# Input projection of a Hyena layer: a new order of splits, transposes and side loads at the end of each chunk

## The chip, the cores and the metric

The kernel runs on one core of a Trainium2 chip. The metric is the device time of one execution, in microseconds (us). The time before is the median of three runs.

## What is computed

The reference is one inference step of a two-layer backbone over 1024 latent and 256 context tokens, in float32. Layer 0 mixes tokens by a gated long convolution (Hyena), layer 1 by neighbourhood attention; a SwiGLU feed-forward follows each. The change lies in layer 0, in the input projection with what follows it directly:

```
m = silu(cvec) @ w + b                      # modulation rows, per layer, for c and c_ctx
hs = xs * (1.0 + sc1_s) + sh1_s             # modulated input (and hp for the context)
z = centred_conv3(u @ w_in, sconv_w, sconv_b)   # w_in: (1024, 3 * 1024)
x0, x1, v = jnp.split(z, 3, axis=-1)
y = bidir_long_conv(v * x1, k_fwd, k_bwd, bias) * x0
return y @ w_out
```

## The kernel before, in words

Channels lie on partitions, tokens along the free axis (1280 of them: 1024 latent, 256 context). Each fp32 product is made of three fp32r products: a number is split into a high and a low part, and `products` (L153) adds high x high, high x low and low x high in the chunks 512, 512 and 256 of tokens.

Weights come in entries of 128 x 1024. Entry c goes through two buffers, c % 2: SyncE loads it (`load_entry`, w_raw), ScalarE makes the high part (`split_hi`, L139), GpSimd the low part (`split_lo`, L145), TensorE uses it (eight k tiles, 72 matmuls, w_used counts finished entries). `load_entry` of entry c waits until entry c - 2 is split; `split_hi` of entry c waits for its load and until TensorE has finished entry c - 2.

The stage of the change makes the projection in 8 chunks of 128 channels, numbered by i (0 to 3) and cc (0, 1). A chunk has three roles, one entry each, numbered j = 3 cc + role within i. Role 0 gives x1, role 1 gives v and role 2 gives x0. TensorE writes role j to bank group ps_in j % 2. For every role ScalarE copies the bank to za or zb with a scale and a bias (L514, counted by z_ok), and VectorE adds the other two taps with four operations (L631 and L636; counted by conv). In role 1 VectorE then multiplies zb by za (s_ok, L641), and folds the product into its even and odd halves in za (L646 and L647; counted by fold). SyncE stores zb to HBM: s_d after role 1, x0_d after role 2 (in the trace of before the latter has the name x_d). The copy of role 2 to zb waits until s_d is stored.

The folded za is transposed, ten blocks of 128 x 128, in three groups named by `TR`: group r has blocks b0 to b1 and goes to a bank, pt (ps_tr) or pa (ps_ad), by `transposes(r)` on TensorE (L732). `high(i, cc, r)` on ScalarE (L488) copies the group out of its bank as the high part, `low(i, cc, r)` on VectorE (L603) makes the low part out of the bank and the high part. In the trace the high parts are a_hi and the low parts a_lo. The counters are tr, th_ok and tl_ok; three more for each chunk, and tr and tl_ok start at one.

Into the same stage is put work for later stages: 24 tiles of modulation rows. SyncE loads tile n to one of two buffers (`load_ada(n)`, L337, t_tail), and waits first until tile n - 2 has been used; VectorE reduces it against silu(c) for c and c_ctx (`ada_rows`, L615, two reductions for each tile).

The order on each engine is that of the code. There is no planner: each engine's loop over i, cc and role is written out, and waits on the counters tie them. Where the stage ends, a barrier of all engines stands before the next one.

Of the kernel before, what the change touches and what calls it, by code (L numbers as in the profile page):

```python
# [53 lines left out]
def hyena_natten_step(nc, t):  # L54
    ctx = ExitStack()
    with ctx:
# [134 lines left out]
        with stage() as st:  # L191
            ei = E_FILT
# [52 lines left out]

            block = st.enter_context(nc.Block())

            TR = ((0, 4, pt), (4, 8, pa), (8, 10, pt))
            ps_mlp = pg[1]

            def bank(s):
# [27 lines left out]
            @block.sync  # L279
            def _(sp):  # L280
                for dst, src in ((feats[:, :], t["feats"]), (w1[:, :], t["pe_w1"]), (w2[:, :], t["pe_w2"]),
                                 (fcol[:, :], t["fcol"])):
                    sp.dma_start(dst, src).then_inc(m_in, 16)
                for dst, src in ((cvec[:, :, :], t["cvec"]), (negt[:, :], t["negt"]), (par[:, :], t["par"]),
                                 (ident[:, :], t["ident"])):
                    sp.dma_start(dst, src).then_inc(c_in, 16)

                def load_gen(q):
                    sp.dma_start(w3[:, q % 2, :, :], t["pe_w3"][q, :, :, :]).then_inc(f_w[q % 2], 16)
                    sp.dma_start(dec[:, q % 2, :, :], t["dec"][q, :, :, :]).then_inc(f_w[q % 2], 16)  # L290

                def load_early(b):
                    sp.dma_start(adw[b // 4][:, 2 * (b % 4):2 * (b % 4) + 2, :],
                                 t["ada"][2 * b:2 * b + 2, :, :].rearrange("a p k -> p a k")).then_inc(ag_in[b], 16)

                def load_x(k):
                    sp.dma_start(xr[k // 4][:, k % 4, 1, :], t["x"][k, :, :]).then_inc(x_in[k], 16)

                load_gen(0)
                for b in range(4):  # L300
                    load_early(b)
                load_entry(sp, 0, wsrc(0))
                load_entry(sp, 1, wsrc(1))
                for b in range(4, 8):
                    load_early(b)
                load_gen(1)
                for j in range(2, 10):
                    load_entry(sp, j, wsrc(j)[:, 0:basis_width(j)], width=basis_width(j))
                for s in range(40):
                    q, j = s // 10, s % 10  # L310
                    if s in (2, 12):
                        sp.wait_ge(pe_k, 10 * q + 10)
                        sp.wait_ge(win_ok, 10 * q + 10)
                        load_gen(q + 2)
                    if s == 30:
                        sp.wait_ge(dft, 30)
                        for k in range(4):
                            load_x(k)
                    if 32 <= s <= 35:
                        sp.wait_ge(dft, s)  # L320
                        load_x(s - 28)
                    sp.wait_ge(spec_ev, 1 + s + 1)
                    a = j // 2
                    for side, tile in enumerate((a, 4 + (a ^ 1)) if j < 8 else (8, 9)):
                        sp.dma_start(spec[tile, :, j % 2, 256 * q:256 * q + 256], gout[:, s % 4, side, :]).then_inc(g_out[s % 4], 16)
                    if s == 20:
                        load_entry(sp, ei, wsrc(ei))
                        load_entry(sp, ei + 1, wsrc(ei + 1))
                for b in range(4):
                    sp.wait_ge(g_out[b], 320)  # L330

                sp.sem_inc(x0_out, 1)

                def load_ada(n):
                    if n >= 2:
                        sp.wait_ge(ad_ok, 2 * n - 2)
                    sp.dma_start(awr[n % 2], t["ada_t"][n, :, :].rearrange("p (a k) -> p a k", k=128)).then_inc(a_in[n % 2], 16)  # L337
                sp.wait_ge(dft, 40)
                sp.dma_start(cb[:, :, :], t["crow"]).then_inc(cb_in, 16)
                load_ada(0)  # L340
                load_ada(1)
                for i in range(4):
                    for cc in range(2):
                        for role in range(3):
                            j = 3 * cc + role
                            load_entry(sp, ei + 2 + j, wsrc(i * 6 + (ei + 2 + j)), i, 6)
                            if i < 3 and role == 0:
                                load_ada(8 * i + 4 * cc + 2)
                                load_ada(8 * i + 4 * cc + 3)
                            if role == 2:  # L350
                                sp.wait_ge(s_ok, i * 2 + (cc + 1))
                                sp.dma_start(s_d[i * 2 + cc, :, :], zb[:, :]).then_inc(s_out, 16)
                        sp.wait_ge(conv, 1 + i * 6 + (3 * cc + 3))
                        sp.dma_start(x0_d[i * 2 + cc, :, :], zb[:, :]).then_inc(x0_out, 16)
                        if 8 * i + 4 * cc + 4 < 24:
                            load_ada(8 * i + 4 * cc + 4)
                            load_ada(8 * i + 4 * cc + 5)
                sp.wait_ge(s_out, 128)
                sp.wait_ge(x0_out, 1 + 128)
# [44 lines left out]
            def _(act):  # L404
# [61 lines left out]
                for s in range(40):  # L466
                    q, j = s // 10, s % 10
# [26 lines left out]
                for i in range(4):  # L494
                    for cc in range(2):
                        for role in range(3):
                            j = 3 * cc + role
                            if role == 2:
                                high(i, cc, 0)
                                high(i, cc, 1)  # L500
                            split_hi(act, ei + 2 + j, i, 6)
                            act.wait_ge(w_used, i * 6 + (ei + j + 1))
                            if role == 0:
                                act.wait_ge(tr, 1 + i * 6 + 3 * cc)
                                dst = za
                            elif role == 1:
                                act.wait_ge(x0_out, 1 + i * 32 + 16 * cc)
                                dst = zb
                            else:
                                act.wait_ge(s_out, i * 32 + (16 * cc + 16))  # L510
                                act.wait_ge(fold, i * 2 + (cc + 1))
                                dst = zb
                            tile = conv_p[:, i * 6 + j:i * 6 + j + 1, :]
                            act.activation(dst[:, :], pg[j % 2][:, 0:TOK], ACT.Identity,  # L514
                                           scale=tile[:, 0, 1:2], bias=tile[:, 0, 3:4]).then_inc(z_ok, 1)
                        high(i, cc, 2)

            @block.vector
            def _(dve):
# [99 lines left out]
                for i in range(4):  # L619
                    for cc in range(2):  # L620
                        for role in range(3):
                            j = 3 * cc + role
                            if role == 2:
                                low(i, cc, 0)
                                low(i, cc, 1)
                            z, src = (za, zb, zb)[role], pg[j % 2]
                            w = conv_p[:, i * 6 + j:i * 6 + j + 1, :]
                            dve.wait_ge(z_ok, i * 6 + (j + 1))
# [10 lines left out]
                            if role == 1:  # L639
# [6 lines left out]
                                    dve.tensor_tensor(za[:, p0:p0 + h], zb[:, p0:p0 + h], back, ALU.add)  # L646
                                    ins = dve.tensor_tensor(za[:, p0 + h:p1], zb[:, p0:p0 + h], back, ALU.subtract)  # L647
                                ins.then_inc(fold, 1)
                            if i < 3 and role == 0:
                                ada_rows(range(8 * i + 4 * cc, 8 * i + 4 * cc + 2))  # L650
                        low(i, cc, 2)
                        if i < 3:
                            ada_rows(range(8 * i + 4 * cc + 2, 8 * i + 4 * cc + 4))
                        if i == 3 and cc == 0:
                            dve.wait_ge(ad_ok, 48)
                            dve.tensor_tensor(mod[:, 16:40, :], acc_a[:, :, :],
# [3 lines left out]
            def _(pe):  # L660
# [75 lines left out]
                for i in range(4):  # L736
                    for cc in range(2):
                        for role in range(3):
                            j = 3 * cc + role
                            pe.wait_ge(w_split, i * 6 + (ei + j + 1))  # L740
                            if i * 6 + j >= 2:
                                pe.wait_ge(conv, 1 + i * 6 + (j - 1))
                            for k in range(KT):
                                if j == 0:
                                    x_done(pe, k)
                                if role == 2 and k == 7:
                                    pe.wait_ge(fold, i * 2 + (cc + 1))
                                    pe.wait_ge(tl_ok, 1 + i * 6 + 3 * cc)
                                    transposes(0)
                                    transposes(1)  # L750
                                last = products(pe, ei + j, [(k, xk(k, 0), xk(k, 1), pg[j % 2])], CHUNKS,
                                                k == 0, k == KT - 1)
                                if k == KT - 1:
                                    last.then_inc(w_used, 1)
                        pe.wait_ge(tl_ok, 1 + i * 6 + (3 * cc + 1))
                        transposes(2)
        e0 = E_FILT + E_IN

# [1600 lines left out]
```

## Time and profile before

| | |
|---|---|
| median of 3 runs | 3919.28 us (3914.44 to 3932.74) |
| the profiled execution's own time | 3919.28 us |
| its span | 3917.2 us |
| mean granted TensorE clock | 0.97 of full speed |
| TensorE busy | 3621.0 us, 92% of the span |
| VectorE busy | 1534.9 us, 39% |
| ScalarE busy | 1034.3 us, 26% |
| GpSimd busy | 1228.4 us, 31% |
| the stage of the change | from about 252 to 617 us of the span |

A time in a row is in us from the span's start. The span lies inside the execution's own time. In a row with x6, six instructions in a run are merged, with the start of the first. SPq is SyncE issuing a DMA. What stands in brackets is how long the engine was idle before, and what released it. The clock is given as a share of full speed.

### The profile page before, as it was taken

To read this page: it belongs to the slowest core of one execution; us is meant where nothing else is said; L and a number is where in the kernel's file an instruction comes from. 1 tells how busy PE (TensorE), PEld (TensorE's weight loads), DVE (VectorE), ACT (ScalarE), POOL (GpSimd) and SP (SyncE) were. 2 spreads that over 40 slices of the span, in tenths; PEclk is the share of its full clock that TensorE was granted. 3 is DMA by queue.
4 is the path that set the end of the run, shared out by engine and by line. 5 is a ranking of instruction groups with operands and counts; after the bars stand their busy time and mean duration, and the time that the engine had idled before them with its cause. 6 is when DMAs were issued, how large, how long until landed. Compare 5 with 4: busy or idle time off the path is not lost. (4 is left out here: it accounts for less than half of the span.)

```text
span 3917.2 us, 49174 instructions
## 1 busy us (share of the span) xinstructions
PE 3621.0 (92%) x19244; PEld 3078.2 (79%) x19244; DVE 1534.9 (39%) x2498; ACT 1034.3 (26%) x1548; POOL 1228.4 (31%) x815
## 2 busy tenths in 40 slices
PE   8999998798899999999969996888899999999996
PEld 7788886577788888888758875888777888888885
DVE  2765544364434433444431114666431122211126
ACT  1432111032511111111242214666534111111113
POOL 1531114433522222222351304555343222222222
PEclk9999998899999999999979998999999999999998
DMA  2252325543112221112143427666301111111111
GB/s 114 92 174 102 115 92 165 193 180 147 44 65 76 70 76 65 65 65 76 57 159 133 159 102 193 150 151 150 116 28 35 41 34 42 38 38 34 43 34 59
DMA packets 175912, 369.18 MB, mean 94 GB/s; under 512 B 16983, under 2 KB 102487, under 8 KB 173560
## 3 DMA queue, kind: packets, MB, share of 16 engines
q1 hardware_dynamic: 170296, 356.21, 28.3%
q10 hardware_dynamic: 5440, 10.49, 0.8%
q8 instruction: 128, 2.10, 0.2%
q14 instruction: 48, 0.39, 0.0%
HBM read 286.93 MB, written 79.69 MB: 94 GB/s over the span
## 5 line engine op out<-in xcount | busy, mean ns | idle before, releaser
L145 POOL TENSOR_TENSOR w_lo<-w_raw,w_hi 128x1024 fp32r<-128x1024 f32 x214 | 513.9, 2402 | 1497.2 <-ACT w_hi L139 1497.2
L153 PE MATMUL ps_r<-a_hi,w_hi 128*128 128x512 f32 (+1 forms) x2112 | 538.9, 358 | 13.8 <-POOL a_lo L1375 11.4
L153 PE MATMUL ps_r<-a_hi,w_lo 128*128 128x512 f32 (+1 forms) x2112 | 535.3, 357 | 0.0
L153 PE MATMUL ps_r<-a_lo,w_hi 128*128 128x512 f32 (+1 forms) x2112 | 535.2, 356 | 0.0
L139 ACT ACTIVATE w_hi<-w_raw 128x1024 fp32r<-128x1024 f32 (+1 forms) x221 | 229.5, 1039 | 1040.8 <-PE ps_r L153 465.3
L153 PEld LDWEIGHTS ps_r<-a_hi,w_hi 128*128 128x128 f32 x2112 | 350.6, 188 | 85.0 <-POOL a_lo L1375 19.2
L153 PEld LDWEIGHTS ps_r<-a_hi,w_lo 128*128 128x128 f32 x2112 | 350.5, 188 | 62.4
L153 PEld LDWEIGHTS ps_r<-a_lo,w_hi 128*128 128x128 f32 x2112 | 350.5, 188 | 62.3 <-issue 1.0
L1552 DVE TENSOR_TENSOR hid_l<-hid_l,ps_r 128x1280 f32<-128x1280 f32 x44 | 65.5, 1489 | 848.4 <-PE ps_r L153 848.4
L1567 DVE SCALAR_TENSOR_TENSOR x_t_l<-ps_r,mod,x_t_l 128x1024 f32<-128x1024 f32 x320 | 268.2, 880 | 295.6 <-PE ps_r L153 295.6
L1402 POOL TENSOR_TENSOR hid_lo_l<-hid_l,hid_hi_l 128x1280 fp32r<-128x1280 f32 x44 | 140.4, 3191 | 517.1 <-ACT hid_hi_l L1321 517.1
L153 PE MATMUL ps_in<-x_split_f,w_hi 128*128 128x512 f32 (+1 forms) x1152 | 256.6, 357 | 2.9 <-DVE gout_f L568 2.9
L1489 DVE CUSTOM_DVE_ANT_0 ps_x<-ada_w_l,silu_c_l 128x1024 f32<-128x1024 f32 x116 | 199.6, 1721 | 104.4 <-DMA ada_w_l<-in_ada_t 101.9
L153 PE MATMUL ps_r<-hid_hi_l,w_lo 128*128 128x512 f32 (+1 forms) x960 | 238.6, 356 | 0.0
L153 PE MATMUL ps_r<-hid_lo_l,w_hi 128*128 128x512 f32 (+1 forms) x960 | 238.6, 356 | 0.0
L153 PE MATMUL ps_r<-hid_hi_l,w_hi 128*128 128x512 f32 (+1 forms) x960 | 238.5, 356 | 0.0
L153 PEld LDWEIGHTS ps_in<-x_split_f,w_hi 128*128 128x128 f32 x1152 | 189.9, 189 | 36.3 <-DVE gout_f L568 3.1
L1321 ACT ACTIVATE hid_hi_l<-hid_l 128x1280 fp32r<-128x1280 f32 x44 | 56.1, 1275 | 570.1 <-DVE hid_l L1552 570.1
L2038 PE MATMUL ps_o<-pt_hi,v_hl 128*128 128x256 f32 (+1 forms) x832 | 171.7, 295 | 31.5 <-DVE a_lo L2185 14.7
L153 PEld LDWEIGHTS ps_r<-hid_lo_l,w_hi 128*128 128x128 f32 x960 | 158.3, 188 | 28.4
L153 PEld LDWEIGHTS ps_r<-hid_hi_l,w_lo 128*128 128x128 f32 x960 | 158.3, 188 | 28.4
L153 PEld LDWEIGHTS ps_r<-hid_hi_l,w_hi 128*128 128x128 f32 x960 | 158.3, 188 | 28.4
(216 smaller groups left out, 6272.6 us busy)
## 6 DMA issues: line engine op xcount, KB each, us to landing
w_raw<-in_w_all SPq DMA_DIRECT2D x213, 512.0 KB, 3.3
ada_w_l<-in_ada_t SPq DMA_DIRECT2D x59, 512.0 KB, 3.3
q_hl<-q_d SPq DMA_DIRECT2D x64, 320.0 KB, 5.6
v_hl<-v_d SPq DMA_DIRECT2D x128, 128.0 KB, 2.8
t_tail_f<-in_ada_t SPq DMA_DIRECT2D x24, 512.0 KB, 3.9
k_hl<-k_d SPq DMA_DIRECT2D x32, 384.0 KB, 8.3
spec<-gout_f SPq DMA_DIRECT2D x80, 128.0 KB, 2.1
g_spec_c<-spec ACTq DMA_DIRECT2D x20, 512.0 KB, 4.7
```

Of the source, the lines that this page charges most:

```text
L139: act.activation(wh[:, s, 0:width], raw[:, s, 0:width], ACT.Copy).then_inc(w_hi, 1)
L145: pool.tensor_tensor(wl[:, s, 0:width], raw[:, s, 0:width], wh[:, s, 0:width].bitcast(F32), ALU.subtract).then_inc(w_split, 1)
L153: last = pe.matmul(out[:, c0:c1], w[:, c % 2, blk * 128:blk * 128 + 128], x[:, c0:c1], start=start and b == 0 and term == 0, stop=stop and ...
L1321: act.activation(hh[:, i % 2, k, :], sg[:, :], ACT.Copy).then_inc(hh_ok, 1)
L1402: pool.tensor_tensor(hl[:, i % 2, k, :], sg[:, :], hh[:, i % 2, k, :].bitcast(F32), ALU.subtract).then_inc(hl_ok, 1)
L1489: dve.tensor_tensor_reduce(out=px[:, :], in0=w[:, :], in1=vec[:, q, :], scale=1.0, scalar=0.0, op0=ALU.mult, op1=ALU.add, accum_out=acc_a[ ...
L1552: dve.tensor_tensor(sg[:, :], sg[:, :], pg[1][:, 0:TOK], ALU.mult).then_inc(gated, 1)
L1567: ins = dve.scalar_tensor_tensor(xt[:, m, p0:p1], pg[m % 2][:, p0:p1], gate[:, p:p + 1], xt[:, m, p0:p1], ALU.mult, ALU.add)
L2038: last = pe.matmul(ps_o[:, q0:q0 + nq], vt[:, b, hl, :], x[:, x0:x0 + nq // 128, :].rearrange("p a b -> p (a b)"), start=n == 0 and term = ...
```

## The change

For the three groups of transposes the banks are given anew: groups 0 and 1 both use pt, group 2 uses pa. Only group 0 is transposed before the last k tile of role 2, and groups 1 and 2 after the role. On ScalarE the split of an entry comes ahead of high(0) in role 2, and high(1) goes behind the copy of role 2, as low(1) does on VectorE. The tiles of modulation rows are spread two, one and one over role 0, role 1 and the chunk's end, where they were two and two over role 0 and the end; their loads are moved alike. TensorE's wait for conv has other numbers at j = 0.

```
-            TR = ((0, 4, pt), (4, 8, pa), (8, 10, pt))
+            TR = ((0, 4, pt), (4, 8, pt), (8, 10, pa))
...
                             load_entry(sp, ei + 2 + j, wsrc(i * 6 + (ei + 2 + j)), i, 6)
-                            if i < 3 and role == 0:
-                                load_ada(8 * i + 4 * cc + 2)
-                                load_ada(8 * i + 4 * cc + 3)
+                            if i < 3:
+                                for n in ((2, 3), (4,), ())[role]:
+                                    if 8 * i + 4 * cc + n < 24:
+                                        load_ada(8 * i + 4 * cc + n)
                             if role == 2:
                                 sp.wait_ge(s_ok, i * 2 + (cc + 1))
                                 sp.dma_start(s_d[i * 2 + cc, :, :], zb[:, :]).then_inc(s_out, 16)
                         sp.wait_ge(conv, 1 + i * 6 + (3 * cc + 3))
                         sp.dma_start(x0_d[i * 2 + cc, :, :], zb[:, :]).then_inc(x0_out, 16)
-                        if 8 * i + 4 * cc + 4 < 24:
-                            load_ada(8 * i + 4 * cc + 4)
+                        if 8 * i + 4 * cc + 5 < 24:
                             load_ada(8 * i + 4 * cc + 5)
...
+                            split_hi(act, ei + 2 + j, i, 6)
                             if role == 2:
                                 high(i, cc, 0)
-                                high(i, cc, 1)
-                            split_hi(act, ei + 2 + j, i, 6)
                             act.wait_ge(w_used, i * 6 + (ei + j + 1))
...
+                        high(i, cc, 1)
                         high(i, cc, 2)
...
                             if role == 2:
                                 low(i, cc, 0)
-                                low(i, cc, 1)
...
-                            if i < 3 and role == 0:
-                                ada_rows(range(8 * i + 4 * cc, 8 * i + 4 * cc + 2))
+                            if i < 3 and role < 2:
+                                n = 8 * i + 4 * cc
+                                ada_rows(range(n, n + 2) if role == 0 else range(n + 2, n + 3))
+                        low(i, cc, 1)
                         low(i, cc, 2)
                         if i < 3:
-                            ada_rows(range(8 * i + 4 * cc + 2, 8 * i + 4 * cc + 4))
+                            ada_rows(range(8 * i + 4 * cc + 3, 8 * i + 4 * cc + 4))
...
-                            if i * 6 + j >= 2:
+                            if j >= 2:
                                 pe.wait_ge(conv, 1 + i * 6 + (j - 1))
+                            elif role < 2:
+                                pe.wait_ge(conv, 1 + i * 6)
                             for k in range(KT):
...
                                 if role == 2 and k == 7:
                                     pe.wait_ge(fold, i * 2 + (cc + 1))
-                                    pe.wait_ge(tl_ok, 1 + i * 6 + 3 * cc)
+                                    pe.wait_ge(tl_ok, 1 + i * 6 + (3 * cc - 1))
                                     transposes(0)
-                                    transposes(1)
...
                         pe.wait_ge(tl_ok, 1 + i * 6 + (3 * cc + 1))
+                        transposes(1)
                         transposes(2)
```

## Rows read from the trace of the kernel before

**Rows 1.** The page's busy time of engines.
```profile
PE 3621.0 (92%) x19244; PEld 3078.2 (79%) x19244; DVE 1534.9 (39%) x2498; ACT 1034.3 (26%) x1548; POOL 1228.4 (31%) x815
```

**Rows 2.** TensorE by time, transposes: start us, us, engine, line, operation.
```profile
292.90 0.60 PE L732 MATMUL ps_tr<-ident,za_f 128*128 128x128 f32 x4
...
561.39 0.60 PE L732 MATMUL ps_tr<-ident,za_f 128*128 128x128 f32 x4
...
604.27 0.60 PE L732 MATMUL ps_tr<-ident,za_f 128*128 128x128 f32 x4
```

**Rows 3.** ScalarE by time, the undisturbed chunk and its end.
```profile
535.54 1.06 ACT L139 ACTIVATE w_hi<-w_raw 128x1024 fp32r<-128x1024 f32 x1 [11.52 <-PE ps_in L153]
...
549.47 1.06 ACT L139 ACTIVATE w_hi<-w_raw 128x1024 fp32r<-128x1024 f32 x1 [11.55 <-PE ps_in L153]
...
604.90 0.60 ACT L488 ACTIVATE a_hi<-ps_tr 128x512 fp32r<-128x512 f32 x1 [10.19 <-PE ps_tr L732]
...
607.15 1.06 ACT L139 ACTIVATE w_hi<-w_raw 128x1024 fp32r<-128x1024 f32 x1 [1.16 <-PE ps_in L153]
608.11 1.40 ACT L514 ACTIVATE zb_f<-ps_in,par 128x1280 f32<-128x1280 f32 x1
```

**Rows 4.** Waits from 245 to 615 us: us in total, times, longest.
```profile
ACT w_hi L139 <- DMA w_raw<-in_w_all: 153.6, 11, 14.4
...
PE ps_tr L732 <- DVE za_f L647: 8.4, 5, 2.5
```

**Rows 5.** VectorE by time, last reduction of role 0 and end of the fold.
```profile
322.84 0.08 DVE L615 DVE_READ_ACCUMULATOR2_ANT ada_acc_f<- 128x1 f32 x1
...
337.01 0.28 DVE L647 TENSOR_TENSOR za_f<-zb_f 128x128 f32<-128x128 f32 x1
```

**Rows 6.** SyncE's DMA issues by time.
```profile
320.30 3.18 SPq L337 DMA_DIRECT2D t_tail_f<-in_ada_t  x2
323.53 1.13 SPq L131 DMA_DIRECT2D w_raw<-in_w_all  x2
```

**Rows 7.** ScalarE's splits of roles 0 and 1 in the second chunk.
```profile
312.08 1.06 ACT L139 ACTIVATE w_hi<-w_raw 128x1024 fp32r<-128x1024 f32 x1 [13.67 <-DMA w_raw<-in_w_all]
...
328.25 1.06 ACT L139 ACTIVATE w_hi<-w_raw 128x1024 fp32r<-128x1024 f32 x1 [13.79 <-DMA w_raw<-in_w_all]
```

**Rows 8.** VectorE's reductions in the stage: busy us, mean ns.
```profile
L615 DVE CUSTOM_DVE_ANT_0 t_tail_f<-t_tail_f,silu_c_f 128x1024 f32<-128x1024 f32 x48 | 58.7, 1222 | 2.9 <-DVE ada_acc_f L615 0.5
```

**Rows 9.** VectorE by time, end of the last chunk.
```profile
605.53 0.69 DVE L603 TENSOR_TENSOR a_lo<-ps_tr,a_hi 128x512 fp32r<-128x512 f32 x1 [4.15 <-ACT a_hi L488]
...
609.54 1.67 DVE L631 SCALAR_TENSOR_TENSOR zb_f<-ps_in,par,zb_f 128x1023 f32<-128x1023 f32 x2 [2.72 <-ACT zb_f L514]
611.25 1.67 DVE L636 SCALAR_TENSOR_TENSOR zb_f<-ps_in,par,zb_f 128x1023 f32<-128x1023 f32 x2
```

**Rows 10.** DMA issues: count, KB each, median us to landing.
```profile
w_raw<-in_w_all SPq DMA_DIRECT2D x213, 512.0 KB, 3.3
...
s_d<-zb_f SPq DMA_DIRECT2D x8, 640.0 KB, 2.9
```

**Rows 11.** TensorE after long gaps; one stretch's busy time with PEclk, its clock.
```profile
617.17 1.19 PE L153 MATMUL ps_fw<-a_hi,w_hi 128*128 128x512 f32 x2 [9.90 <-PEq L78]
...
623.72 0.63 PE L153 MATMUL ps_fw<-a_hi,w_lo 128*128 128x512 f32 x2
...
617.00:622.40 5.40, 5.23 (x12) 4.18 (x13) 0.00 (x0) 0.52 (x1) 0.00 (x0) 0.50 0.74 258
...
732.41 1.19 PE L153 MATMUL ps_fw<-a_hi,w_hi 128*128 128x512 f32 x2 [7.84 <-DVE y_prod_c L904]
...
736.38 0.63 PE L153 MATMUL ps_fw<-a_hi,w_lo 128*128 128x512 f32 x2
```

**Rows 12.** TensorE at its longest wait for the fold, and that stretch's clock.
```profile
382.95 0.66 PE L732 MATMUL ps_tr<-ident,za_f 128*128 128x128 f32 x4 [2.51 <-DVE za_f L647]
...
382.90:387.00 4.10, 4.05 (x19) 3.53 (x20) 1.29 (x2) 1.08 (x2) 0.00 (x0) 0.67 0.15 64
```

## The prediction

> **What bounds the kernel now.** I read the page first [rows 1]: TensorE is busy 92% of the span, so whatever idles it is paid nearly in full. The change touches one stage, the input projection of the Hyena layer; the first transposes of it start at 292.90 and the last chunk's at 604.27 [rows 2]. The projection is 8 chunks (i, cc) of three roles, one weight entry each. I name three moments of a chunk: E0, E1 and E2, when TensorE has issued the last product of role 0, 1 and 2. ScalarE's splits of successive entries, released by those products, are 535.54 and 549.47, so a role takes 13.93 us [rows 3]. The two chunks with no modulation rows in them are 604.27 - 561.39 = 42.88 us apart [rows 2]: three roles (41.79) and 1.09 for ten transposes and their hand-over; four of the ten are about 0.45 of it, by their share.
>
> Then the waits [rows 4]: TensorE idles 8.4 us, five times, before transposing, for the fold of za. From 292.90 to 604.27 are 311.37 us, seven periods of 42.88 are 300.16: 11.2 us are lost to such waits and what they drag behind. The cause is one row further: ScalarE's splits wait 153.6 us in all for DMA of w_raw. The loads of weights stand behind loads of modulation rows in SyncE's queue, and these wait for VectorE to have read the tile two before. In one chunk VectorE's last reduction of a role ends at 322.92, the weight load is issued at 323.53, its split starts at 328.25, and the fold ends at 337.01 + 0.28 = 337.29, where TensorE's wait ends too [rows 5 to 7]. Split to split is 16.17 where TensorE needs 13.93.
>
> **The change part by part.** *Recovered.* One of the two tiles at the chunk's end moves to role 1, so the next chunk's role 0 entry is issued earlier. The end of a chunk, after conv, has one tile to reduce (two reductions of 1.22 us and their read, about 2.6 with hand-over) and not two [rows 8]. Its split then starts at E0. Role 0 still has two tiles, so role 1's entry is still late: E0 + 16.17 is E1 + 2.24. From that split to the end of the fold are 337.29 - 328.25 = 9.04 us, thus E1 + 11.3; TensorE reaches k = 7 at E1 + 12.2 (seven eighths of 13.93). The fold wait goes, with 0.9 to spare: all 11.2 us come back. What is late next is in the following two points.
>
> *The order on ScalarE.* Before, both high() calls of role 2 stand ahead of split_hi, the first at 604.90, under the products of k = 7; the split comes at 607.15 after the last product [rows 3]. Split_hi of entry ei+2+j waits for w_used of entry ei+j, which in role 2 is the product that TensorE is then finishing. After, high(0) stands behind this split and can't start under the products. TensorE's transposes(1) need pt free, which is low(0), which needs high(0). So TensorE, at E2, waits for: split start 0.1, high(0) 0.97 later (607.15 to 608.11 is this step [rows 3]), low(0) 0.63 after high(0) starts (604.90 to 605.53) and 0.69 long [rows 9], in all 2.4, then six transposes 0.65: the next chunk starts at E2 + 3.05. Of a boundary's 1.09 before, 0.45 stays under transposes(0), so 0.64 compares: 2.4 us more at a boundary where nothing else is late. Cover that is gone: three products, 1.75 us.
>
> *The load moved into role 1.* load_ada(B+4) (B is 8i + 4cc) waits for tile B+2, which VectorE now reduces after the fold: E1 + 11.3 + 2.6 = E1 + 13.9. SyncE's rows come in the order of the code [rows 6]. Behind this wait stand the weight load of role 2 and the store s_d; the weight load was ready since early in role 1. Load_ada goes out at E1 + 14.2, the weight load at E1 + 14.6 (the reduction's end at 322.92, two load_ada over at 320.30 + 3.18 = 323.48, the second of them, about 0.3 long, begun near 323.15, the weight load at 323.53 [rows 5, 6]), and its split can start 4.7 to 4.8 later (323.53 to 328.25 [rows 6, 7]), at E1 + 19.4. E2 is E1 + 14.4. So the split is 5.0 us late, and since high(0) now stands behind it, TensorE's gap is 5.0 + 3.05 = 8.05, added 7.4. Before, this same load had been issued right behind role 1's entry and cost nothing; it isn't the load but high(0)'s place behind it that makes TensorE pay. This holds where tile B+4 exists: five chunks, (0,0) to (2,0).
>
> *The wait for conv.* For j = 0 TensorE now waits for conv of entry i*6 - 1, the one just finished in the other bank, where it had waited for i*6 - 2. That is at i = 1, 2, 3. ScalarE starts z 0.5 after high(0) (0.60 long, and the next instruction starts 0.1 before its end, as at 607.15 and 608.11), VectorE's first operation starts 1.43 after z (608.11 to 609.54) and the four end 3.4 later (612.9) [rows 3, 9]. With no late load: 0.1 + 0.97 + 0.5 + 1.43 + 3.4 = 6.4, gap 6.45, added 5.8; transposes(1) and (2) lie inside. With the late load z starts at E2 + 6.5. It also waits for the store of s_d, issued at E1 + 15.1 behind two loads: alone 2.9 [rows 10]; an entry takes 3.3 over the kernel [rows 10] and 4.7 with a load just ahead (323.53 to 328.25), so about 1.4 for each ahead; 5.7 in all, E1 + 20.8 or E2 + 6.4, no later than z is anyway. Gap 11.4, added 10.8. Two boundaries are of this kind ((0,1) and (1,1)), one has the conv wait alone (after (2,1)), three the late load alone, one neither (after (3,0)).
>
> *The clock.* In gaps this long it falls. After 9.90 us idle the granted clock is 0.50, the level of 1.2 GHz, in 617.0 to 622.4; from 617.17 to 623.72 sixteen matmuls take 6.55 us where sixteen take 3.7 at the full clock (a role streams 30720 columns in 13.93, so 512 take 0.232): 2.8 lost. After 7.84 us: 732.41 to 736.38, ten matmuls in 3.97 for 2.3, 1.6 lost [rows 11]. A wait of 2.51 can bring it down too, to a mean of 0.67 in 382.9 to 387.0 [rows 12]; such a fall is part of the 11.2. I take the mean of the two, 2.2, for each of the six long gaps, 13.2, bounds 1.6 and 2.8; the one short gap gets nothing. The Trainium skill (TensorE: Matmul & The Clock Gate, "Terms") puts the penalty at the throttled time multiplied by the share of pulses withheld: half of 5.4 us at the first of these gaps, 2.7, and the trace agrees there with 2.8. By that gap alone the six would cost 16, 3 us more than my term; after 7.84 us of idleness the clock rose sooner.
>
> *Free parts.* ps_ad and ps_tr have one shape; the copies out of them keep their kinds and number. The last chunk's end: z is 0.5 later after E2, transposes(1) no longer precede E2 (0.45); high(1), low(1), low(2) add 1.1 on VectorE to 613.3 counted from conv's end, under the store of x0 [rows 9], which alone takes 2.9. Zero; without this cover 1. The tiles' reductions fit VectorE's idle; GpSimd's split of the late entry is not needed until a role later.
>
> **The sum.** 3 x 7.4 + 2 x 10.8 + 5.8 + 2.4 = 52.0; clock 13.2; recovered -11.2: +54.0. The profiled execution's own time is 3919.28 (2.1 more than its span of 3917.2), and that is also the median of the three runs. 3919.3 + 54.0 = 3973.
>
> Bounds. Low: the late load lands in 3.3 (split 3.5 late), the clock costs 1.6 each: 3 x 5.9 + 2 x 9.2 + 8.2 + 9.6 - 11.2 = +43, 3962. High: each of two loads in a row takes 0.6 more than in rows 6 and 7, role 1's (so the fold shifts) and the late one; the store lands 2 later; the clock 2.8: 3 x 8.6 + 2 x 13.4 + 8.2 + 16.8 - 11.2 = +66, 3985.
>
> **The rivals.**
> *The late load doesn't bite* (it is issued or lands before E2). Then three boundaries cost 5.8 and four 2.4: 27.0, the clock 3 x 2.2, less 11.2: +22, 3942. For it: before, these loads were always early in role 2. Against: tile B+2 ends at E1 + 13.9 by rows.
> *Not slower.* high(0) gets through under k = 7, and conv is early enough: the boundary costs nothing and the recovered waits alone remain: 3919.3 - 11.2 = 3908, which is no change by measure. It decides at a mean cost of a boundary of 11.2 / 7 = 1.6 us. Against it: split_hi waits for the last product of role 2, the row at 607.15 shows it start only then, and ScalarE's rows come in the order of the code.
> *Dearer.* The fold wait stays: role 1's split comes over 3.1 after E1 (0.9 more than 2.24), which one load slower by a fifth is enough for (4.7 to 5.6). Then up to 1.5 at five chunks again, 7.5, and the clock at 2.8 (3.6 more), with the transfers of the late group 1 us slower at five boundaries: +16 on mine, 3989.
>
> **How the numbers follow.** Mine 0.71, late load harmless 0.10, not slower 0.04, dearer 0.15. A measurement of this kernel tells about 0.5%, 20 us. Forecast and dearer lie beyond it on the slow side; the harmless load, at 22, falls on either side, half each; the not-slower case is within it. Faster by over 0.5% needs 20 us, where 11.2 are there to be had: 0.01. Same 0.09, slower 0.90. Range 3942 to 3996: from the harmless load to somewhat over the dearer case.
>
> **What would show it.** ScalarE's wait for w_raw in role 2 of the first five chunks, about 4 us past TensorE's last product; high(0) behind the split; TensorE waiting for low(0) (L603) at every boundary, 2.4 us or about 7.4, and for conv at 3 boundaries; no wait of transposes for za (L647); SyncE's weight load of role 2 right behind load_ada at E1 + 14; the granted clock down after the long gaps; chunk periods of about 50 (late), 54 (late and conv) us and a clock loss of 2 on top, 48.7 + 2 and 45.3. Wrong I am if the projection's stretch from first to last transposes(0) is not longer by 45 to 65 us, or if a change elsewhere pays it back; I know of none, as the stage ends in a barrier.

## The result, and the profile after

The changed kernel is slower: 3987.1 us (median of 4 runs, 3980.1 to 3990.5) against 3923.9 (4 runs, 3914.4 to 3932.7), ratio 1.016, 95% interval 1.013 to 1.019, so +63 us with +51 to +75 as its interval. The forecast was 3973, +54, in a range of 3942 to 3996. The profiled execution took 3985.86 us, span 3984.1, where the one of before took 3919.28 and 3917.2: +66.6 and +66.9.

The waits of the changed kernel, from 245 to 690 us (us in total, times, longest):

```profile
ACT w_hi L139 <- DMA w_raw<-in_w_all: 161.8, 11, 15.8
...
PE ps_tr L733 <- DVE a_lo L603: 48.9, 8, 8.9
...
PE ps_in L153 <- issue: 8.5, 3, 3.2
...
PEld ps_tr L733 <- DVE za_f L646: 0.7, 2, 0.4
```

These answer to [rows 4]. TensorE's own wait (PE) for the fold of za is gone, as the forecast had it; its weight loads (PEld) still wait for it, 0.7 us in all. In its place TensorE waits 48.9 us, eight times, for low(0) (L603), and 8.5 us, three times, for what the profile can't name ("issue"): that is the new wait for conv. TensorE by time, the transposes after role 2 and what stands behind the conv wait:

```profile
295.59 0.60 PE L733 MATMUL ps_tr<-ident,za_f 128*128 128x128 f32 x4
305.91 1.12 PE L733 MATMUL ps_tr<-ident,za_f 128*128 128x128 f32 x4 [7.98 <-DVE a_lo L603]
...
348.79 0.66 PE L733 MATMUL ps_tr<-ident,za_f 128*128 128x128 f32 x4
359.98 1.11 PE L733 MATMUL ps_tr<-ident,za_f 128*128 128x128 f32 x4 [8.79 <-DVE a_lo L603]
...
364.18 2.47 PE L153 MATMUL ps_in<-x_split_f,w_hi 128*128 128x512 f32 x6 [2.66 <-issue]
...
416.93 1.11 PE L733 MATMUL ps_tr<-ident,za_f 128*128 128x128 f32 x4 [8.36 <-DVE a_lo L603]
...
471.47 1.11 PE L733 MATMUL ps_tr<-ident,za_f 128*128 128x128 f32 x4 [8.91 <-DVE a_lo L603]
...
528.14 1.12 PE L733 MATMUL ps_tr<-ident,za_f 128*128 128x128 f32 x4 [7.61 <-DVE a_lo L603]
...
575.27 0.66 PE L733 MATMUL ps_tr<-ident,za_f 128*128 128x128 f32 x4 [2.42 <-DVE a_lo L603]
...
625.99 0.66 PE L733 MATMUL ps_tr<-ident,za_f 128*128 128x128 f32 x4 [2.42 <-DVE a_lo L603]
...
668.50 0.60 PE L733 MATMUL ps_tr<-ident,za_f 128*128 128x128 f32 x4
```

Five gaps of 7.6 to 8.9 us where a fifth tile (B+4, where B is 8i + 4cc as in the prediction) is loaded in role 1, then gaps of 2.42 where none is. From the first to the last transposes(0) are 668.50 - 295.59 = 372.9 us, where [rows 2] give 311.4: 61.5 of the 66.9 lie here. Of the rest 2.7 come before 295.59. 2.4 of these are clock: from 252 to 258 us the granted clock was 0.50, after a gap of 2.83 us, and in the execution of before it was 1.00, after one of 2.87. That isn't of the change, as a second profiled execution of the changed kernel (the last run below) had 1.00 there too, after 2.87. 2.6 lie in the other stages.

The chain that makes the gap can be read on SyncE, ScalarE and VectorE. What a text here calls the weights of a role is the entry that is loaded and split during that role; TensorE uses it two roles later. So TensorE doesn't need the late weights yet. It stands still because high(0) and the copy to zb come behind their split in ScalarE's order. SyncE's issues at the end of the first chunk:

```profile
297.46 0.54 SPq L337 DMA_DIRECT2D t_tail_f<-in_ada_t  x1
298.05 0.66 SPq L131 DMA_DIRECT2D w_raw<-in_w_all  x1
298.75 0.43 SPq L353 DMA_DIRECT2D s_d<-zb_f  x1
```

ScalarE at the same place (the split and high(0), its first two rows, stand the other way round in [rows 3]):

```profile
303.59 1.06 ACT L139 ACTIVATE w_hi<-w_raw 128x1024 fp32r<-128x1024 f32 x1 [15.24 <-DMA w_raw<-in_w_all]
304.55 0.58 ACT L488 ACTIVATE a_hi<-ps_tr 128x512 fp32r<-128x512 f32 x1
305.25 1.42 ACT L513 ACTIVATE zb_f<-ps_in,par 128x1280 f32<-128x1280 f32 x1
```

And VectorE, the reduction of tile B+2 and then low(0):

```profile
297.35 0.08 DVE L615 DVE_READ_ACCUMULATOR2_ANT ada_acc_f<- 128x1 f32 x1
305.17 0.69 DVE L603 TENSOR_TENSOR a_lo<-ps_tr,a_hi 128x512 fp32r<-128x512 f32 x1 [7.74 <-ACT a_hi L488]
```

The reduction ends at 297.43, the two loads go out at once, the weights' split starts at 303.59, high(0) at 304.55, low(0) at 305.17, and TensorE's transposes(1) at 305.91. The Trainium skill (DMA: Bandwidth & Descriptors, "Anatomy of one DMA — SWDGE (gpsimd) path") says that DMA engines don't wait on semaphores, any wait being made by the issuing engine before it hands the transfer over. The trace agrees, here with SyncE as the issuing engine: nothing of the weights' own holds them back in role 2 ([rows 6] show role 2's load going out together with role 1's), and yet they are issued at 298.05, behind the tile's load at 297.46.

### The profile page after: what moved, and what is told of

The parts are those of the page before. It is cut to its first block and busy times, and to the rows that moved or that the text cites. A ratio compares the mean times of both kernels' runs of the same rounds, so it can differ in the third digit from the quotient of the medians.

```text
span 3984.1 us, 49175 instructions
## 1 busy us (share of the span) xinstructions
PE 3646.8 (92%) x19244; PEld 3099.3 (78%) x19244; DVE 1535.5 (39%) x2498; ACT 1035.3 (26%) x1548; POOL 1229.5 (31%) x815
## 5 line engine op out<-in xcount | busy, mean ns | idle before, releaser
L153 PE MATMUL ps_in<-x_split_f,w_hi 128*128 128x512 f32 (+1 forms) x1152 | 266.8, 368 | 11.3 <-issue 8.5
```

The source lines that it names most:

```text
L153: last = pe.matmul(out[:, c0:c1], w[:, c % 2, blk * 128:blk * 128 + 128], x[:, c0:c1], start=start and b == 0 and term == 0, stop=stop and ...
```

## The experiments

The ratio is to the kernel before on the same chip (which took 3928 to 3931 us there). "Stretch" is from the first to the last transposes(0), in us, in the one profiled execution of each kernel: 311.4 before, 372.9 after, and 7 x 42.88 = 300.2 with no wait at all.

| kernel | ratio | 95% interval | stretch |
|---|---|---|---|
| changed, again | 1.0155 | 1.0138 to 1.0172 | 371.3 |
| changed, high(0) ahead of the split | 1.0117 | 1.0096 to 1.0138 | 359.2 |
| changed, old conv wait | 1.0111 | 1.0094 to 1.0128 | 361.3 |
| changed, weights ahead of the tile | 1.0059 | 1.0043 to 1.0076 | 340.3 |
| changed, all three | 0.9968 | 0.9957 to 0.9978 | 304.6 |
| before, tiles moved only | 1.0061 | 1.0040 to 1.0082 | 334.7 |
| before, tiles moved, weights ahead | 0.9966 | 0.9953 to 0.9978 | 301.0 |
| before, order and banks only | 1.0045 | 1.0026 to 1.0064 | 325.5 |
| before, two loads behind role 1's weights | 0.9957 | 0.9942 to 0.9972 | 300.2 |
| changed, gaps filled with matmuls | 1.0135 | 1.0108 to 1.0161 | 366.2 |
| changed, store ahead of the loads | 1.0134 | 1.0117 to 1.0151 | 365.7 |

**high(0) ahead of the split.**

```
+                            if role == 2:
+                                high(i, cc, 0)
                             split_hi(act, ei + 2 + j, i, 6)
-                            if role == 2:
-                                high(i, cc, 0)
```

> The changed kernel with high(0) put back ahead of split_hi in role 2, nothing else. Theory (TensorE pays for the late load only because high(0) stands behind the split that waits for it): the wait for low(0) nearly vanishes at all boundaries, since high(0) and low(0) fit under the 1.75 us of products of k = 7; the split of role 2 stays about 6 us late; the three boundaries with the conv wait keep 12, 12 and 6 us. Saved: 8.8 + 9.2 + 8.4 + 2.6 at the other four, their clock falls (about 6), and 0.5 at each of the three: about 36 us, so about 3951, ratio to before 1.007. Rival A (the late load stops TensorE by itself, wherever high(0) stands): only the four times 2.6 us of the short part go, about 3976. Rival B (using one bank pt for two groups is the cost, as transposes(1) must come after the role): the wait for low(0) stays 1 us or more at each boundary.

Measured 1.0117, 3973 us where 3951 had been expected. The waits for low(0) vanished as my theory had it, 0.2 us in all, so rival B falls; yet the stretch fell by 12 to 14 us and not by 36. It is rival A, with its 3976, that comes near. TensorE's waits in this kernel, 245 to 690 us:

```profile
PE ps_in L153 <- issue: 25.3, 3, 10.4
PE ps_tr L733 <- DVE za_f L646: 17.9, 3, 6.3
...
PE ps_tr L733 <- DVE a_lo L603: 0.2, 1, 0.2
```

The late load is paid elsewhere: at three boundaries in the conv wait, up to 10.4 us, and at three others in the wait for the fold, up to 6.3 us, one chunk later. That contradicts a sentence of the prediction, that it isn't the load but high(0)'s place that makes TensorE pay. The other runs had to settle it.

**Tiles moved only**, on the kernel before: the loads and `ada_rows` as in the change, all else as it was. Of the edit, the lines put in for role 0 and role 1 (those at the chunk's end are as in the change too):

```
+                            if i < 3:
+                                for n in ((2, 3), (4,), ())[role]:
+                                    if 8 * i + 4 * cc + n < 24:
+                                        load_ada(8 * i + 4 * cc + n)
...
+                            if i < 3 and role < 2:
+                                n = 8 * i + 4 * cc
+                                ada_rows(range(n, n + 2) if role == 0 else range(n + 2, n + 3))
```

> The kernel before with only the change's new spread of tiles (two, one, one) and of their loads, B+4 ahead of role 2's weight load. The split of role 2 will be about 6 us late. Theory (TensorE doesn't pay for this lateness while high(0) and high(1) stand ahead of the split): the waits for za go, no new wait of TensorE appears: 11 us saved, about 3913. Rival (the late load costs by itself): slower than before by 20 us or more.

Measured 1.0061 where a gain had been expected: my theory fell and the rival held. TensorE's waits for the fold, 245 to 690 us, and two of them by time:

```profile
PE ps_tr L733 <- DVE za_f L647: 23.4, 5, 6.9
...
344.46 1.11 PE L733 MATMUL ps_tr<-ident,za_f 128*128 128x128 f32 x4 [6.18 <-DVE za_f L647]
...
394.32 1.11 PE L733 MATMUL ps_tr<-ident,za_f 128*128 128x128 f32 x4 [4.61 <-DVE za_f L647]
```

ScalarE's splits of role 2, 0, 1 and 2 tell why:

```profile
304.72 1.06 ACT L139 ACTIVATE w_hi<-w_raw 128x1024 fp32r<-128x1024 f32 x1 [7.75 <-DMA w_raw<-in_w_all]
319.23 1.06 ACT L139 ACTIVATE w_hi<-w_raw 128x1024 fp32r<-128x1024 f32 x1 [11.22 <-DMA w_raw<-in_w_all]
335.37 1.06 ACT L139 ACTIVATE w_hi<-w_raw 128x1024 fp32r<-128x1024 f32 x1 [13.77 <-DMA w_raw<-in_w_all]
353.47 1.06 ACT L139 ACTIVATE w_hi<-w_raw 128x1024 fp32r<-128x1024 f32 x1 [6.40 <-DMA w_raw<-in_w_all]
```

All are released by a DMA, none by TensorE. They are 14.5, 16.1 and 18.1 us apart, 48.8 for a chunk, where TensorE needs 42.9. Each load waits for a tile, each tile for a conv, each conv for a split, each split for a load: a closed loop that doesn't pass TensorE. In the kernel before it was open at one place, as role 2's weights were issued without waiting for a tile. With the fifth tile in role 1 every role has its tile, the loop is closed, and a lateness isn't made up in the next role but carried on until TensorE waits.

**The same with the weights ahead of the tile.** This run was made to test that loop. Against the tiles-only kernel:

```
-                            if i < 3:
-                                for n in ((2, 3), (4,), ())[role]:
-                                    if 8 * i + 4 * cc + n < 24:
-                                        load_ada(8 * i + 4 * cc + n)
+                            if i < 3 and role == 0:
+                                load_ada(8 * i + 4 * cc + 2)
+                                load_ada(8 * i + 4 * cc + 3)
                             if role == 2:
                                 sp.wait_ge(s_ok, i * 2 + (cc + 1))
                                 sp.dma_start(s_d[i * 2 + cc, :, :], zb[:, :]).then_inc(s_out, 16)
+                                if 8 * i + 4 * cc + 4 < 24:
+                                    load_ada(8 * i + 4 * cc + 4)
```

> The kernel before with the new spread of tiles (two, one, one) and the fifth tile's load behind role 2's weight load and behind the store of s_d. It differs from the tiles-only run by that one place in SyncE's queue. New theory, after that run was 29 us slower than expected and TensorE waited up to 6.9 us for the fold of the next chunk: the late load makes a loop (load, split, copy, conv, tile, next load) that needs 49 us for a chunk where TensorE needs 42.9, so the lateness goes from chunk to chunk until TensorE waits, wherever high(0) stands. With the load out of the loop no wait for za over 1 us and chunks of 42.9 to 43.5 us: about 11 us faster than before. Rival (the reduction of tile B+2 between the fold and low(0) is what delays): the waits and 49 us chunks stay.

Measured 0.9966. (The tiles-only run took 3952.6 us, 40 over the 3913 expected of it; the 29 above is its distance from 3924.) One wait for za is left, of 0.17 us:

```profile
PE ps_tr L734 <- DVE za_f L648: 0.2, 1, 0.2
```

The stretch is 301.0. One place in SyncE's queue is the difference between 0.6% slower and 0.3% faster, 3953 and 3916 us. The loop is the cause of that cost, and the tile's reduction on VectorE between the fold and low(0) isn't.

**Weights ahead of the tile, in the changed kernel** (the same edit).

> The changed kernel with the fifth tile's load (B+4) issued after role 2's weight load and after the store of s_d, nothing else; tiles are still reduced two, one, one. Theory: role 2's split starts with TensorE's last product at all boundaries, the wait for low(0) is 2.4 us at each and not 7.6 to 8.9 at five; 12.7 becomes 6.1 twice. Saved 6.2 x 3 + 6.6 x 2 = 32 us and 0 to 5 of clock: about 3953. The rest, +30 on before, is high(0)'s place (2.6 at four boundaries) and the conv wait (6.1 at three), and clock, less the 11 recovered. Rival (the order on ScalarE alone makes the gaps, the load is in time): no change, 3987. Rival (the load in its new place still comes late, as the buffers turn only when tile B+2 is reduced): the next chunk's loads are late instead, and splits of role 0 wait.

Measured 3952.5, 1.0059. TensorE's waits, 245 to 690 us:

```profile
PE ps_tr L734 <- DVE a_lo L604: 19.3, 8, 2.4
PE ps_in L153 <- issue: 9.3, 3, 3.2
```

Eight waits of 2.42 us: the late load accounts for all that is over 2.42. The conv wait stays (9.3). The next chunk's loads are not late instead, but for one wait for za of 1.2 us.

**The old conv wait, in the changed kernel.**

```
-                            if j >= 2:
+                            if i * 6 + j >= 2:
                                 pe.wait_ge(conv, 1 + i * 6 + (j - 1))
-                            elif role < 2:
-                                pe.wait_ge(conv, 1 + i * 6)
```

> The changed kernel with TensorE's wait for conv as it was before (entry i*6 + j - 2), nothing else. Theory: at the three boundaries between values of i the second idle stretch, 2.7 to 3.2 us behind the transposes, goes, and these cost what the others cost: 12.7 to about 8.8 twice and 6.1 to 2.6 once, 11 us, and perhaps 1 to 2 of clock: about 3975. Rival (the conv wait is covered, TensorE would wait for the split of weights or the bank anyway): no change, 3987.

Measured 3973.0, 1.0111; against the changed kernel's 1.0155 that is 17 us, with about 9 either way. The stretch is 361.3, so 10 to 11.6 us less, which lies within that. The three waits are gone and the low(0) waits are as before (48.9 us): the wait is a cost of its own.

**All three together.**

> The changed kernel with all three put back or mended: high(0) ahead of the split, the old conv wait, the tile's load behind the weight load. What stays of the change: tiles reduced two, one, one; one bank for groups 0 and 1; transposes(1) after the role. Theory: no cost is left and the 11.2 us of waits for the fold are recovered: about 3913 where before is 3924, ratio 0.997. Rival (some cost is in what stays, the bank or the transposes after the role): slower than before by 5 us or more.

Measured 0.9968, 12.6 us faster than before. The rival falls. What stays of the change is not quite free: the stretch is 304.6, 4.4 us over 300.2, and TensorE still waits 2.3 us for low(0) (four times, at most 0.61 us) and 0.8 for the fold.

**Order and banks only**: the changed kernel with the tiles, the loads and the conv wait of before.

> The changed kernel with the tiles, their loads and the conv wait of before; what is left of the change is the order on ScalarE and VectorE, the bank of group 1 and the transposes after the role. Theory: 2.6 us at each of seven boundaries (18 us), the waits for za stay (8.4 to 11 us, already in before), and in some of these short gaps the clock falls, 1.6 us each: +18 to +29, 3942 to 3953. Rival (the order costs only where a load is late): as before, 3924.

Measured 1.0045, 3944.9 against 3931.4: +13.5. The place of high(0) costs where no load is late too: eight waits of 2.42. But I had expected the fold waits to stay, and they don't; of TensorE's waits in the stage (245 to 690 us) one is left between the chunks:

```profile
PE ps_tr L732 <- DVE a_lo L603: 19.3, 8, 2.4
```

TensorE, held 2.4 us at each boundary, needs 45.5 us for a chunk, and loads that were late for 42.9 are in time for that. The costs don't add: the waits at the boundary take the place of the waits for the fold. The stretch is 325.5, 25.4 over 300.2: seven times 2.6, and about 1.5 in each of four chunks whose clock fell.

**Two loads behind role 1's weights**, on the kernel before.

```
-                            if i < 3 and role == 0:
+                            if i < 3 and role == 1:
                                 load_ada(8 * i + 4 * cc + 2)
                                 load_ada(8 * i + 4 * cc + 3)
```

> The kernel before with one edit: the loads of tiles B+2 and B+3 are issued after role 1's weight load and not after role 0's. Theory (the five waits for the fold come from role 1's weights standing behind these two loads in SyncE's queue): role 1's split starts with TensorE's product, the fold is done over 1 us ahead of k = 7, TensorE's waits for za go from 8.4 us to 0: 11 us saved, about 3913. Rival (the two tile reductions on VectorE in role 0 delay the fold): the waits stay.

Measured 0.9957, 3911.8 against 3931.4, the lowest ratio of all, though its interval overlaps those of 0.9966 and 0.9968. TensorE has no wait for za left. TensorE's first transposes of the first, second and last chunk:

```profile
293.76 0.60 PE L732 MATMUL ps_tr<-ident,za_f 128*128 128x128 f32 x4
...
336.64 0.60 PE L732 MATMUL ps_tr<-ident,za_f 128*128 128x128 f32 x4
...
593.92 0.60 PE L732 MATMUL ps_tr<-ident,za_f 128*128 128x128 f32 x4
```

Every chunk is 42.88 us. The 11.2 us of the stretch that were there to be had are had by moving one condition. The medians differ by 19.6 us, and by 11 to 23 with the interval; what of that lies beyond the 11.2, if anything, isn't shown.

**The gaps filled.** To price the clock, 30 matmuls whose result nothing uses go into the five long gaps.

```
+                        if 8 * i + 4 * cc + 4 < 24:
+                            pe.wait_ge(tl_ok, 1 + i * 6 + 3 * cc)
+                            for _ in range(30):
+                                pe.matmul(pa[:, :], xk(0, 0)[:, 0:128], xk(0, 0)[:, 0:512], start=True, stop=True)
                         pe.wait_ge(tl_ok, 1 + i * 6 + (3 * cc + 1))
```

> The changed kernel with 30 unneeded matmuls of 512 columns into the free bank pa (7.0 us) in the gap behind role 2 at the five boundaries with a late load; they give nothing to the output. The gaps are 7.6 to 8.9 us, so the boundary is no longer, and TensorE is busy in it. Theory (13 us of the loss are the clock that falls in the long gaps): the clock doesn't fall at these five, the role stretches after them lose less, 8 us together, and the transposes run at the full clock, 1.7 us: 5 to 10 us saved, about 3979; where the conv wait follows the clock may still fall. Rival (slow matmuls behind the gap have another cause, or the clock falls anyway): no change or slower, 3987 or more.

Measured 1.0135, against 1.0155 and 1.016: the intervals overlap, so the times alone show no gain. The profiles show one. The first five chunks by stretch (its start and end, length, busy us of PE, PEld, DVE, ACT and POOL, then the granted clock, the DMA share and GB/s):

```profile
293.90:345.80 51.90, 49.94 (x258) 42.01 (x257) 24.61 (x37) 8.57 (x9) 7.17 (x3) 1.00 0.29 97
345.80:403.00 57.20, 52.20 (x258) 43.70 (x257) 24.21 (x37) 8.54 (x9) 7.18 (x3) 0.94 0.26 88
403.00:454.20 51.20, 50.00 (x258) 42.14 (x257) 24.63 (x37) 8.55 (x9) 7.17 (x3) 1.00 0.28 98
454.20:511.80 57.60, 52.25 (x259) 43.75 (x258) 24.37 (x37) 8.57 (x9) 7.17 (x3) 0.94 0.25 87
511.80:563.60 51.80, 49.90 (x258) 42.04 (x257) 24.53 (x37) 8.57 (x9) 7.16 (x3) 1.00 0.35 120
```

The same five of the changed kernel, without the filling:

```profile
295.60:348.80 53.20, 45.22 (x229) 38.06 (x227) 23.91 (x37) 8.58 (x9) 7.16 (x3) 0.94 0.28 94
348.80:406.20 57.40, 45.90 (x228) 38.36 (x227) 24.45 (x37) 8.57 (x9) 7.15 (x3) 0.88 0.26 87
406.20:460.20 54.00, 45.64 (x226) 38.53 (x227) 24.48 (x37) 8.57 (x9) 7.16 (x3) 0.91 0.27 93
460.20:518.20 58.00, 46.41 (x229) 38.94 (x228) 25.35 (x37) 8.57 (x9) 7.16 (x3) 0.88 0.25 86
518.20:570.50 52.30, 44.69 (x228) 37.88 (x227) 24.04 (x37) 8.57 (x9) 7.16 (x3) 0.93 0.34 119
```

Where TensorE stays busy in the gap the clock is 1.00 through the chunk, and the three chunks with no conv wait are 1.3, 2.8 and 0.5 us shorter; where the conv wait follows, 3.3 to 3.4 us idle after the filling, the clock falls all the same, to a mean of 0.94. The five differ by 5.2 us in sum. The Trainium skill (TensorE: Matmul & The Clock Gate, "HAM oscillation — how this bites in real kernels") describes bursts of matmuls parted by waits for DMA, each of which starts at the lower clock; these rows agree, with 0.88 to 0.94 without the filling, and with it 1.00 in the three chunks where TensorE doesn't wait for conv.

**The store ahead of the loads.**

```
+                            if role == 1:
+                                sp.wait_ge(s_ok, i * 2 + (cc + 1))
+                                sp.dma_start(s_d[i * 2 + cc, :, :], zb[:, :]).then_inc(s_out, 16)
                             if i < 3:
                                 for n in ((2, 3), (4,), ())[role]:
...
-                            if role == 2:
-                                sp.wait_ge(s_ok, i * 2 + (cc + 1))
-                                sp.dma_start(s_d[i * 2 + cc, :, :], zb[:, :]).then_inc(s_out, 16)
```

> The changed kernel with the store of s_d issued in role 1, ahead of the fifth tile's load and role 2's weight load, nothing else. It tests the terms that were mis-sized: weights came 5.5 to 6.0 us after their issue, not 4.8, and the copy to zb began 0.5 us later still. Theory (the 640 KB store right behind the weight load shares the DMA engines with it, and the copy of role 2 waits for it): weights land 4.8 after issue, the five waits for low(0) are 6.9 to 8.0 and not 7.6 to 8.9, the copy starts right behind high(0): 1 us less at three boundaries, 1.5 less at two, about 6 us together. Rival (the weight load is slow for the tile's load ahead of it alone): waits as they were, no change.

Measured 1.0134, 7.8 us under the changed kernel beside it. The two intervals overlap, so it is the waits that show the effect. TensorE's waits for low(0) are 42.7 us in all and 7.8 at most, where they were 48.9 and 8.9; by time:

```profile
305.02 1.12 PE L733 MATMUL ps_tr<-ident,za_f 128*128 128x128 f32 x4 [6.88 <-DVE a_lo L603]
...
357.91 1.11 PE L733 MATMUL ps_tr<-ident,za_f 128*128 128x128 f32 x4 [7.81 <-DVE a_lo L603]
```

The weights' split starts 4.4 to 4.9 us after their issue (298.22 to 302.70 in the first chunk), and the copy to zb 0.48 after high(0), not 0.63 to 0.70. So the store behind the load was what I had left out of the load's time.

**The changed kernel again.**

> The changed kernel again, unedited, beside the others on one chip. All theories: the ratio of 1.016 as before within its interval; the stretch from the first to the last chunk's first transposes near 373 us, with the clock's falls differing by some us between executions.

Measured 1.0155, the stretch 371.3. The five long gaps are 7.8 to 8.9 us again.

## Why the forecast came out, and where it missed

The stretch grew by 61.5 us. I divide it at two marks in each chunk, the transposes(0) and the first product of the next chunk's role 0 (561.39 [rows 2] and 564.14 in the last but one chunk of before, so 2.75 us where nothing is late, and 40.13 from there to 604.27). The first boundary of the changed kernel is 295.59 to 307.10, 11.51, so 8.8 over. What the seven stretches of roles take over 40.13 is put down to the clock, as TensorE's matmuls show no wait in them; in the filled kernel those at a clock of 1.00 take 40.1.

| term | predicted | measured |
|---|---|---|
| fold waits recovered | -11.2 | -11.2 |
| boundary, late load (3) | 7.4 each | 8.8, 9.2, 8.4 |
| boundary, late load and conv (2) | 10.8 each | 12.6, 12.7 |
| boundary, conv alone (1) | 5.8 | 6.1 |
| boundary, neither (1) | 2.4 | 2.6 |
| clock, in the roles | 13.2 | 12.3 |
| sum | 54.0 | 61.5 |

*Recovered*: the amount is right in this kernel, as TensorE's waits for za are gone, but the 0.9 us to spare was not there: in the second and third chunk the fold ends 0.06 us before the transposes start (348.73 and 348.79 in the second). And the reason given is the weaker part. The order-only run recovers the fold waits with no tile moved, as TensorE had become slower; in the tiles-only run the new spread of tiles brings more of them, 23.4 us where before had 8.4. What takes them away in both runs that try it, 0 and 0.2 us left, is the weights' place ahead of tiles.

*The order on ScalarE*: right, 2.42 us at every boundary where nothing else is late, as worked out from [rows 3, 9].

*The load moved into role 1*: the step that missed. That the load makes role 2's split late, and the gap long, is right; the size is off: a wait for low(0) of 5.0 + 2.4 was forecast, 7.6 to 8.9 came. The term that was mis-sized is the time from the weights' issue to their split, 5.5 to 6.0 us (298.05 to 303.59 in the first chunk) and not the 4.7 to 4.8 of [rows 6, 7], where no store stood behind the load. The store-first run gives it back. (Among its signs the prediction has this split about 4 us past TensorE's last product, where its own working has 5.0; in the first chunk it was 5.7, 297.93 to 303.59.) And wrong is the sentence that it isn't the load but high(0)'s place that makes TensorE pay: with ScalarE in its old order altogether the load's place costs 33.7 us of stretch (334.7 against 301.0), in the changed kernel 32.6 (372.9 against 340.3). High(0)'s place decides which wait shows the cost, and adds 2.4 us of its own at each boundary. I had followed the lateness to the split and then only along TensorE; the other way round the loop, from the late copy to the late tile and the next late load, I did not follow.

*The wait for conv*: right in its places and in mechanism, and in size where it stands alone (6.1 for 5.8). With the late load it was 12.6 and 12.7, not 10.8: most of that is the lateness of the split, and the copy to zb, taken to start 0.5 us after high(0), started 0.63 to 0.70 after it, as it waited for the store.

*The clock*: that the sum in the roles is right within 1 us is luck. The six long gaps cost 1.0 to 2.4 each, 10.6 together and not 13.2, and after the short gap at 625.99, which was to cost nothing, the clock fell too, for 1.7. Some 1.7 more stand in the boundary rows, for six transposes at the lower clock at three boundaries (1.19 us instead of 0.63).

*Free parts*: the end of the stage cost nothing to speak of, 681.46 - 668.50 = 12.96 us from the last transposes(0) to the next stage against 617.17 - 604.27 = 12.90.

*The rivals*: the harmless load and the not-slower case are refuted by the rows. The dearer case didn't come, the waits for the fold being 0.7 us in all and on weight loads alone; its total, 3989, is nearer to the measured one than mine, but its reasons are not the ones that the rows show.

## What to carry to other kernels

Before a load is put ahead of another in an in-order queue, follow what its condition waits for all the way round: where each load waits for work that comes out of an earlier load, the queue becomes a loop with a period of its own, and if that period is longer than what the matmuls need, its lateness reaches them somewhere, whichever wait shows it. Put the loads that the critical engine needs first and the ones with conditions behind them. And count such waits as the longer of two loops, not as a sum: taking one away may bring out another of the same size, and holding the critical engine may make one vanish.

## What was unexpected of the hardware

The granted clock fell after idle gaps of TensorE of only 2.4 us in some chunks and not in others: in four of the seven chunk-to-chunk steps of the order-only run, at about 1.5 us each, with eight equal gaps of 2.42. Two of its steps, just behind the gap (the last numbers are the granted clock, the DMA share and GB/s):

```profile
443.10:448.20 5.10, 5.09 (x29) 4.43 (x30) 4.50 (x7) 1.41 (x3) 1.18 (x1) 1.00 0.07 29
488.80:494.00 5.20, 5.16 (x21) 4.37 (x22) 4.55 (x7) 1.45 (x3) 1.22 (x1) 0.67 0.09 35
```

The same gap of 2.8 to 2.9 us ahead of the stage cost 2.4 us in the changed kernel's first profiled execution and nothing in its second or in that of before. What decides it isn't shown.

A weight load of 512 KB with a tile's load ahead of it and a 640 KB store 0.7 us behind it had its split 5.5 to 6.0 us after its issue; with the store moved ahead of both 4.4 to 4.9.
